# Half of a value projection moved from the second block's mixer to the norm between the first FFN and the second mixer

## The edit

The first 512 columns of the V products (two chunks, now named `wv0`) are computed in the norm `ln2_0` of layer 0: two steps of the 16 before the first turned half, two before the second, twelve behind it. ScalarE copies the two banks into `kc`, and GpSimd stores them in DRAM (`value_rows`) and fetches them back in block 2. Block 2 keeps the other 512 columns: four parts of V products in place of eight, each with a dilated step behind it; the first half of the mixed rows is turned ahead of the last dilated step. Banks of PSUM are dealt out anew, and the copies and splits of block 2 stand in another order on ScalarE and VectorE.

```diff
 DIL_STEPS = DIL_H + 3
-WK_BANKS, WQ_BANKS, WV_BANKS, WIDE_BANKS = (4, 5, 2, 3), (6, 7, 0, 1), (4, 5, 0, 1), (6, 7, 0, 1)
-SUMS_OUT2 = (6, 0, 7, 1)
-TURN_BANKS, MEM_BANK, GATING_BANKS = (2, 3, 4, 5), 3, (6, 7)
-MIX2_BANKS = ((4, 5), (2, 3))
-STEP_BEHIND = {1: 6, 2: 7, 3: 8, 4: 9, 5: 10}
-GATING_BEHIND, FIRST_HALF_BEHIND = 3, 7
+WK_BANKS, WQ_BANKS, WV_BANKS, OUT2_BANKS = (4, 5, 2, 3), (4, 5, 0, 1), (4, 5), (4, 5, 0, 1)
+SUMS_OUT2 = (4, 0, 5, 1)
+TURN_BANKS, CROSS_BANKS, MEM_BANK, GATING_BANKS = (2, 3, 4, 5), (2, 3, 6, 7), 3, (6, 7)
+MIX2_BANKS = ((6, 7), (2, 3))
+STEP_BEHIND = {1: 6, 2: 7, 3: 8, 4: 9}
+GATING_BEHIND = 2
+VALUES_AHEAD, VALUES_BETWEEN = 2, 2
 SCORES_BEHIND = (10, 14)
...
-    STREAM += [("f0", ffn_widths(U_FF))] if _l == 0 else [("router", [KD * NE + 1024]), ("wk", [CW] * 3),
+    STREAM += [("f0", ffn_widths(U_FF)), ("wv0", PROJ)] if _l == 0 else [("router", [KD * NE + 1024]), ("wk", [CW] * 3),
                                                          ("f1", ffn_widths(U_MOE))]
 STREAM += [("f2", ffn_widths(U_FF)), ("in2", [KD // 2 * _w for _w in IN2_WIDTHS for _ in range(2)]),
-           ("wv", PROJ * 2), ("out2", PROJ * 2), ("wq", PROJ * 2), ("xo", PROJ * 2), ("f3", ffn_widths(U_FF))]
+           ("wv", PROJ), ("out2", PROJ * 2), ("wq", PROJ * 2), ("xo", PROJ * 2), ("f3", ffn_widths(U_FF))]
...
                 rows(2 + 4 * l, 2, ("emb" if l == 0 else "ln2_0", "x"), T)
+                if l == 1:
+                    pool.wait_ge(sem("values_taken"), T)
+                    pool.dma_start(value_rows, values.rearrange("p t n -> p (t n)")).then_inc(sem("values_kept"), 16)
...
             gating_norm()
             inverse_root(at("mix2a", "sq", 1), rstd[:, 0:2], ((0, 2, ss[:, 0:2], 1.0 / 512),), RMS_EPS)
+            pool.dma_start(xv[:, :, 0:512], value_rows.rearrange("p (t n) -> p t n", t=T)).then_inc(sem("values_back"), 16)
...
+            value_steps = [0]
+
+            def first_values(count):
+
+                for n in range(value_steps[0], value_steps[0] + count):
+                    j, t, k = n // 8, n // 4 % 2, n % 4
+                    c = Chunk(AT["wv0"] + j)
+                    if n % 8 == 0:
+                        chunk(c)
+                    kk = 4 * j + k
+                    wh = whi[:, c.split, :].rearrange("p (k n) -> p k n", k=4)
+                    wl = wlo[:, c.split, :].rearrange("p (k n) -> p k n", k=4)
+                    m = mm3(ps[t][:, :], mem_hi[:, kk, t * P:(t + 1) * P], mem_lo[:, kk, t * P:(t + 1) * P], wh[:, k, :],
+                            wl[:, k, :], start=(kk == 0), stop=(kk == KD - 1))
+                    if (j, t, k) == (1, 0, 3):
+                        m.then_inc(sem("values_first"), 1)
+                    if t == T - 1 and k == 3:
+                        m.then_inc(used, 1)
+                value_steps[0] += count
+
             def turn_tile(stage, t):
...
                 if xt_stage in BY_TILE:
-                    turn_tile(xt_stage, 0)
+                    first_values(VALUES_AHEAD)
+                    turn_half(xt_stage, 0, 0)
+                    first_values(VALUES_BETWEEN)
+                    turn_half(xt_stage, 0, 1)
+                    first_values(4 * T * 2 - value_steps[0])
                     for t in range(T):
                         for j in range(2):
                             in_part(0, j, t)
...
                 for j, t in ((0, 0), (0, 1), (1, 0)):
                     in_part(1, j, t)
+                if l == 1:
+                    pe.wait_ge(sem("values_taken"), T)
                 transpose_x(f"lat{l}", h, kn=3, banks=(0, 1))
                 in_part(1, 1, 1)
...
             pe.wait_ge(sem("mem_again"), 16 * 4)
-            for w in range(8):
-                g, j, t = w // 4, w // 2 % 2, w % 2
+            for w in range(4):
+                j, t = w // 2, w % 2
                 if j == 0:
-                    pe.wait_ge(*{(0, 0): at("in2", "ev1", 5), (0, 1): at("in2", "ev0", 6),
-                                 (1, 0): at("dil", "mx", DIL_H), (1, 1): at("dil", "pt", DIL_H)}[g, t])
-                wide_part("wv", g, j, t, Chunk(AT["wv"] + 2 * g + j), WV_BANKS[2 * g + t], lambda k: again_hi[:, k, :],
-                          lambda k: again_lo[k])
-                if w + 1 in STEP_BEHIND:
-                    dilated_step(STEP_BEHIND[w + 1])
+                    pe.wait_ge(*(at("in2", "ev1", 5), at("in2", "ev0", 6))[t])
+                wide_part("wv", 0, j, t, Chunk(AT["wv"] + j), WV_BANKS[t], lambda k: again_hi[:, k, :], lambda k: again_lo[k])
+                dilated_step(STEP_BEHIND[w + 1])
                 if w + 1 == GATING_BEHIND:
                     gating()
-                if w + 1 == FIRST_HALF_BEHIND:
-                    for t in range(T):
-                        pe.wait_ge(*at("wv", f"ev{t}", 1))
-                    turn_mixed(0)
+            turn_mixed(0)
+            dilated_step(DIL_STEPS - 1)
 
             def half_summed(stage, half):
                 return [(t, half, at(stage, "resid", 2 * half + t + 1)) for t in range(T)]
 
-            pe.wait_ge(sem("ya"), 1)
             for j in range(2):
                 for g in range(2):
                     for t in range(T):
+                        if j == 0 and g == 0:
+                            pe.wait_ge(*at("wv", f"ev{t}", 1))
                         if j == 0 and g == 1:
-                            pe.wait_ge(*at("wv", f"ev{t}", 2))
-                        wide_part("out2", g, j, t, Chunk(AT["out2"] + 2 * j + g), WIDE_BANKS[2 * g + t],
+                            pe.wait_ge(*(at("dil", "mx", DIL_H), at("dil", "pt", DIL_H))[t])
+                        wide_part("out2", g, j, t, Chunk(AT["out2"] + 2 * j + g), OUT2_BANKS[2 * g + t],
                                   lambda k: xth[:, k, :], lambda k: xtl[:, k, :])
                         if (j, g, t) == (0, 1, 0):
                             turn_mixed(1)
                         if (j, g, t) == (1, 1, 0):
-                            transpose_spread("ncross", x, TURN_BANKS, half_summed("out2", 0), last=False)
-            transpose_spread("ncross", x, TURN_BANKS, half_summed("out2", 1))
+                            transpose_spread("ncross", x, CROSS_BANKS, half_summed("out2", 0), last=False)
+            transpose_spread("ncross", x, CROSS_BANKS, half_summed("out2", 1))
             for w in range(16):
                 turned_part("wq", w, WQ_BANKS, "ncross", lambda g, q: None)
                 if w + 1 == SCORES_BEHIND[0]:
...
                     cross_turn(0)
+            pe.wait_ge(sem("values_back"), 16)
...
 
-            def ln_by_tile(stage, ready, upto=0):
+            def ln_by_tile(stage, ready, upto=0, behind=0):
...
                 act.activation(sd[:, 1:2], ss[:, 2:3], ACT.Sqrt, bias=eps[:, 0:1], scale=1.0 / D).then_inc(sem("sd"), 1)
+                advance(behind)
                 split_tile(stage, 1)
...
+                if l == 1:
+                    for t in range(T):
+                        act.wait_ge(*((sem("values_first"), 1) if t == 0 else (used, AT["wv0"] + 2)))
+                        act.activation(values[:, t, :], ps[t][:, :], ACT.Copy).then_inc(sem("values_taken"), 1)
...
                 if l == 0:
-                    advance(in_chunk(1, 1))
-                    ln_by_tile("ln2_0", at("f0", "resid", 4))
+                    advance(AT["wv0"] + 1)
+                    ln_by_tile("ln2_0", at("f0", "resid", 4), in_chunk(1, 0), in_chunk(1, 1))
                 else:
...
             m.then_inc(sem("sq"), 1)
-            evac("wv", 0, 0, xv[:, 0, 0:512], 512, WV_BANKS[0])
+            evac("wv", 0, 0, xv[:, 0, 512:D], 512, WV_BANKS[0])
             act.wait_ge(*at("dil", "o", DIL_H))
             for t in range(T):
                 m = act.activation(prob[:, t, :], r[:, t, 512:D], ACT.Square, accum_out=ss[:, 2 + t:3 + t])
             m.then_inc(sem("sq"), 1)
             advance(AT["out2"] + 1)
             split_mixed(0)
-            evac("wv", 1, 0, xv[:, 0, 512:D], 512, WV_BANKS[2])
             advance(AT["out2"] + 2)
             split_mixed(1)
             advance(AT["out2"] + 3 + LEAD)
-            split_x("ncross", COLS["cross"], banks=TURN_BANKS)
+            split_x("ncross", COLS["cross"], banks=CROSS_BANKS)
             squares_of_x("ncross", lambda t: at("out2", "resid", 3 + t))
...
 
-            def norm_by_tile(stage, row, tile, upto):
+            def norm_by_tile(stage, row, tile, upto, behind=0):
...
                 advance(upto)
                 dve.wait_ge(*at(stage, "sd", T))
                 norm_by_halves(stage, 1, ss[:, 1:2], ALU.add)
+                advance(behind)
...
                 advance(in_chunk(l, 5))
                 dve.wait_ge(used, AT[f"ukv{l}"] + 1)
+                if l == 1:
...
 
                 if l == 0:
-                    norm_by_tile("ln2_0", 4, ffn_sums, in_chunk(1, 1))
+                    norm_by_tile("ln2_0", 4, ffn_sums, AT["wv0"] + 1, in_chunk(1, 1))
...
```

(27 more changed lines are left out.)

## The program it belongs to

```python
y_a = chunked_spatial_gating(z_sgu, ...)
y_b = dilated_mixture_attention(q, k, v).reshape(b, s, D_ATT)
y = jnp.concatenate([rmsnorm(y_a, out_norm_a[l]), rmsnorm(y_b, out_norm_b[l])], axis=-1)
x = x + y @ w_out[l]
h = rmsnorm(x, cross_norm[l])
m = rmsnorm(mem, mem_norm[l])
x = x + memory_cross_attention(h, m, cross_wq[l], cross_wk[l], cross_wv[l], cross_wo[l])

def memory_cross_attention(h, m, wq, wk, wv, wo):
    q = (h @ wq).reshape(b, s, X_HEADS, X_HEAD_DIM)
    k = (m @ wk).reshape(b, nm, X_HEADS, X_HEAD_DIM)
    v = (m @ wv).reshape(b, nm, X_HEADS, X_HEAD_DIM)
```

## Baseline

| | |
|---|---|
| time, median of 3 runs | 2038.57 us (2038.34 to 2038.59) |
| the profiled execution, its span | 2039.05 us, 2037.2 us |
| TensorE busy | 1993.5 us (98%) |
| VectorE busy | 1512.2 us (74%) |
| ScalarE busy | 1244.7 us (61%) |
| GpSimd busy | 103.6 us (5%) |
| chain that ended last | TensorE 92%, VectorE 5%, ScalarE 1%, issue 1% |
| mean granted TensorE clock | 0.996 |

### Profiler output for the unedited kernel

How to read it: one execution, slowest core, us unless ns; L and a number is a source line. 1 busy time by engine, 2 the same in 40 slices (tenths; PEclk the granted TensorE clock), 3 DMA queues, 4 the chain that set the end, 5 groups by cost and what they waited for, 6 DMA issues and landing times.

```text
span 2037.2 us, 26427 instructions
## 1 busy us (share of the span) xinstructions
PE 1993.5 (98%) x9638; PEld 1668.3 (82%) x9638; DVE 1512.2 (74%) x1543; ACT 1244.7 (61%) x1324; POOL 103.6 (5%) x102
## 2 busy tenths in 40 slices
PE   7999999999999999999999999999899999999998
PEld 6978887889888888888888888887688889798886
DVE  6675546676988998898999889899864456655554
ACT  5555444555777777777777777776644455444443
POOL 0011000001000000000000000023000003000000
PEclk9999999999999999999999999999999999999999
DMA  8347654344999999999999999999755554444550
GB/s 330 121 149 293 220 186 154 137 181 174 420 385 383 378 377 369 389 374 381 378 380 384 378 381 377 367 399 372 279 216 185 185 176 165 145 146 176 187 190 33
DMA packets 79658, 555.06 MB, mean 272 GB/s; under 512 B 8976, under 2 KB 9104, under 8 KB 17632
## 3 DMA queue, kind: packets, MB, share of 16 engines
q1 hardware_dynamic: 73728, 522.98, 67.7%
q0 software_dynamic: 5840, 30.85, 4.0%
HBM read 544.88 MB, written 12.58 MB: 274 GB/s over the span
## 4 chain that ended last, share of the span: by engine, by line
PE 92%; DVE 5%; ACT 1%; issue 1%; DMA 0%; POOL 0%; SPq 0%; DVEq 0%; ACTq 0%
PE ps L577 29%; PE ps L579 28%; PE ps L578 28%; DVE wlo L2011 2%; PE ps L895 1%; PE ps L788 1%; ACT whi L1518 1%; PE ps L1217 0%; PE ps L1193 0%; PE ps L1224 0%; PE ps L1093 0%; PE ps L1073 0%; DMA bc<-in_rows 0%; PE ps L1241 0%; PE ps L1240 0%
## 5 line engine op out<-in xcount | busy, mean ns | idle before, releaser
L2011 DVE TENSOR_TENSOR wlo<-raw,whi 128x2048 fp32r<-128x2048 f32 (+4 forms) x505 | 1145.2, 2271 | 288.6 <-ACT whi L1518 282.1
L1518 ACT ACTIVATE whi<-raw 128x2048 fp32r<-128x2048 f32 (+4 forms) x505 | 950.3, 1883 | 182.8 <-PE ps L579 173.6
L577 PE MATMUL ps<-whi,xth 128*128 128x512 f32 (+3 forms) x1856 | 737.5, 397 | 9.0 <-DVE wlo L2011 5.1
L579 PE MATMUL ps<-whi,xtl 128*128 128x512 f32 (+3 forms) x1856 | 716.4, 386 | 0.0
L578 PE MATMUL ps<-wlo,xth 128*128 128x512 f32 (+3 forms) x1856 | 714.7, 385 | 0.0
L577 PEld LDWEIGHTS ps<-whi,xth 128*128 128x128 f32 x1856 | 350.8, 189 | 77.0 <-DVE wlo L2011 9.9
L579 PEld LDWEIGHTS ps<-whi,xtl 128*128 128x128 f32 x1856 | 350.2, 189 | 69.0
L578 PEld LDWEIGHTS ps<-wlo,xth 128*128 128x128 f32 x1856 | 351.5, 189 | 61.6
L579 PE MATMUL ps<-whi,htl 128*128 128x512 f32 (+2 forms) x748 | 290.1, 388 | 0.0
L577 PE MATMUL ps<-whi,hth 128*128 128x512 f32 (+2 forms) x736 | 287.3, 390 | 2.0 <-DVE htl L2304 1.0
L578 PE MATMUL ps<-wlo,hth 128*128 128x512 f32 (+2 forms) x736 | 284.5, 387 | 0.0
(11 more groups left out here) (394 smaller groups left out, 1294.1 us busy)
## 6 DMA issues: line engine op xcount, KB each, us to landing
raw<-in_stream SPq DMA_DIRECT2D x475, 1024.0 KB, 6.6
raw<-in_stream SPq DMA_DIRECT2D x16, 768.0 KB, 4.5
bc<-in_rows POOLq DMA_DIRECT2D x4, 1024.0 KB, 5.8
slot_rows<-in_blank POOLq DMA_DIRECT2D x7, 512.0 KB, 10.6
kc<-slot_rows POOLq DMA_DIRECT2D x7, 512.0 KB, 8.1
sum_rows<-r POOLq DMA_DIRECT2D x7, 512.0 KB, 5.9
raw<-in_stream SPq DMA_DIRECT2D x4, 832.0 KB, 6.4
raw<-in_stream SPq DMA_DIRECT2D x4, 640.0 KB, 3.8
```

The costliest lines, as they stand in the source:

```text
L577: pe.matmul(o, ah, bh, start=start, stop=False, skip_group_check=True)
L579: return pe.matmul(o, al, bh, start=False, stop=stop, skip_group_check=True)
L1518: act.activation(whi[:, c.split, 0:c.width], raw[:, c.raw, 0:c.width], ACT.Copy).then_inc(hi_done, 1)
L2011: dve.tensor_tensor(wlo[:, c.split, 0:c.width], raw[:, c.raw, 0:c.width], f32(whi[:, c.split, 0:c.width]), ALU.subtract).then_inc(lo_done, 1)
```

## On the chip

The edit cost 0.66% of the run time.

The changed kernel takes 2052.72 us (median of six runs, 2050.38 to 2057.16) where the kernel before takes 2038.63 us: 14.1 us more, a ratio of 1.0066 with a 95% interval of 1.0056 to 1.0076. The profiled execution is the slowest of the six, 2057.16 us with a span of 2054.8.

The account below looks back on a forecast made before the run. It took TensorE to run almost without a break around both places, so its waits there count. From 2038.6 us, plus 8.8 for the norm and 1 for block 2, it forecast 2048.4 us, range 2043.5 to 2052.0.

Parts of the forecast that it names:

- The direction: Whole kernel: slower, with a chance of 0.82; same 0.07, faster 0.11.
- both places: Norm: grows by about 8.8 us. Block 2: gain 0, perhaps a loss of 1 us.
- the chain's length at full clock: Block 2, after dilated step 9 (about 1738.0): chain ends near 1750.3, where the out projection started at 1750.81 before.
- The norm grows by 8.8 us: First FFN's end to second mixer: 10.9 us of moved products, less 3.3, plus 1.2.
- 3.3 of holes: Norm: moved products fill 1.5 us of holes before 336.00 and, by estimate, another 1.8 later in the stretch.
- 1.2 for two copies ahead of a split: Norm, ScalarE: two copies out of PSUM, 0.60 us each, ahead of the chunk split at 346.33.
- Block 2 gains nothing: Block 2: 10.9 us of products go, but they hid a chain no product shortens; gain 0.
- Perhaps a loss of 1: Block 2: TensorE may run slow for some us after so long a hole; 1 us in the sum.
- idle time forecast here: Block 2: TensorE will stand idle for about 11 us while the chain runs.
- The other side: Block 2: dilated chain closes up, all 10.9 us come off, 2036.5 us; only chance given: faster 0.11.

## Review

### Why the prediction missed

The prediction was 2048.4 us, 2043.5 to 2052.0; measured were 2052.7, where the kernel before takes 2038.6. The main cause of the 14.1 us more: in the norm the moved products lie on TensorE's path (the change of the norm alone costs 10.6 us for 10.9 us of products), and in block 2 they only filled the time of a chain of other engines, so that taking them out gains nothing and the lower clock in the hole costs time (the change of block 2 alone costs 3.5 us). The direction, both places and, to within half a microsecond, the chain's length at full clock were forecast rightly; the time came out 0.7 us above the range, because one term was too small: what TensorE's lower clock costs behind a hole. It stood at 1 us for block 2 and at nothing for the norm.

- **The norm grows by 8.8 us (48 products, 10.9 us, less 3.3 of holes, plus 1.2 for two copies ahead of a split).** Measured 8.6 from the end of the FFN to the third group of columns. The copies cost 1.0: put behind the split, they let that group start so much earlier after the last half turn. With them the holes come out at 3.3 (10.9 + 1.0 - 8.6), though 1.8 of these were an estimate for which no row was named. In the profile before, ten products there ran at half pace (416 columns every 0.35 us for 0.19), 1.6 us in all, but they did not set the time: in an execution of the old norm in which they ran at full pace the stretch took 17.85 us against 17.84, as TensorE waited 1.24 us for a chunk's split instead.
- **Missed behind the norm.** TensorE waited 1.84 us for the split chunk, and from 362.6 us it ran at 1.2 GHz for a while (0.43 us a product): the stretch to the turn of the latent rows took 10.1 us for 8.5 before, at a granted clock of 0.83. The prediction had no term for it. It costs 1.6 us in the executions that have it: four of the five profiles with that wait. Why the fifth was spared no run shows.
- **Block 2 gains nothing, as the chain from the gating to the out projection lasts as long without products.** Right: TensorE's work from dilated step 9 to the out projection fell from 12.6 to 3.2 us, and the stretch went from 12.8 to 14.1. With the change of block 2 alone and the first half of V left out, 10.9 us of products fewer, the kernel took 2042.9 us against 2039.5.
- **"Perhaps a loss of 1" for the clock.** This is the step that failed: block 2 lost 4.5 us in the profile of the changed kernel. TensorE stood 7.9 us for the scaled rows and 3.1 for the last split; the granted clock of the hole is 0.63. The turn and the last outputs inside the chain ran at 1.2 GHz (the turn 1.97 us, where it is 0.87 at full clock), which delays the out projection by 1.3; its first products followed every 0.43 us until 1768.5, which costs 1.6; and the stretch from its second half has a clock of 0.89 and costs another 1.6 in this execution (nothing in two of the four profiles with the open hole). With 48 useless products in the hole the clock stayed at 1.00, the way from step 9 to the turns for the cross attention was 35.15 us long for 39.51 (35.11 before the change), and the kernel took 2048.4 us beside 2053.9 for the changed one on the same chip. The profile before already has rows for this term: at the end of the experts TensorE waits 3.8 us (until 1461.93), about a third of the idle time forecast here, and its products behind that follow every 0.43 us until 1466.4:

```profile
1463.47 0.77 PE ps L577
1464.24 0.43 PE ps L578
```

- **The other side (the chain closes up, 2036.5 us) did not come:** the chain is VectorE, ScalarE and GpSimd work that waits for dilated step 9, and that step stands behind the fourth part of the V products in both kernels.

The Trainium skill, TensorE: Matmul & The Clock Gate, section "What's actually happening", says that the engine's clock depends on how busy it has lately been, 1.2 GHz after idling and 2.4 GHz after work. The trace agrees: a mean of 0.63 of full clock in the stretch of the hole and 1.00 where useless products fill it. The section "Wait — 56ns, not 53.3ns?" of the same page of the Trainium skill has 426.7 ns from start to start of products of 512 columns at the low clock and 215.7 at the high one. The products here follow every 0.43 us at the low clock, as there, and every 0.23 us at the high one, a little more than there; what was measured here counts.

### What to carry to other kernels

Before work is moved off a busy engine, follow what the next step waits for: if a chain of other engines lasts as long as the products beside it, the products are filling and cost nothing there, while the place they go to pays for them. A TensorE that is busy for 98% of the span does not say that every product is on the path. A hole that opens can cost time of its own where it lets the clock fall (4.4 us here): the short operations inside the chain and the first products behind it run at half pace. So look in the profile before for a wait of similar length, and read from the rows behind it what the low clock costs, when a change leaves the engine idle.

### What the runs showed of the hardware

More work on TensorE made the kernel faster: 48 products of 128x512 without use, 10.9 us, took 4.4 us off the stretch of block 2 that had the hole, from the copy after dilated step 9 to the turns for the cross attention. And the low clock comes unevenly: with the same wait of 1.84 us ahead of the third group of columns, the products behind it fell to half pace in four profiles and not in a fifth. In every profile of the three kernels with the open hole (four executions) the clock fell in it, and the stretch from dilated step 9 to the turns for the cross attention took 38.4 us twice and 39.5 and 39.6; in the four without a hole 35.1 to 35.2.
